# Four stationary operands moved by 32 to 256 bytes in SBUF

**Trace summary.** One profiled execution on the slowest core, in us unless ns is written; L12 is line 12 of the kernel. 1 busy time (PEld: TensorE's weight loads), 2 busy tenths in 40 slices (PEclk: granted clock), 3 DMA queues, 4 the chain that ended last, 5 costly groups with the idle time before them and its releaser, 6 DMA issues.

```text
span 1442.4 us, 17116 instructions
## 1 busy us (share of the span) xinstructions
PE 1417.3 (98%) x6598; PEld 1172.9 (81%) x6598; DVE 874.1 (61%) x813; ACT 710.0 (49%) x723; POOL 74.8 (5%) x91
## 2 busy tenths in 40 slices
PE   7999999999999999999999999999999999999997
PEld 6788888878888888888888878888888878888886
DVE  6869686776454766674644584544674546654536
ACT  4674765545443457553543463443543445453424
POOL 0000000010000200110000110000202101000001
PEclk9999999999999999899999999999999999999999
DMA  9746554465464553355554464655463533654541
GB/s 394 291 150 255 191 178 161 170 240 216 156 232 146 203 184 120 143 185 194 194 188 183 179 235 173 216 188 184 170 218 132 208 142 127 238 179 170 196 184 44
DMA packets 40380, 272.51 MB, mean 189 GB/s; under 512 B 4609, under 2 KB 5505, under 8 KB 8706
## 3 DMA queue, kind: packets, MB, share of 16 engines
q1 hardware_dynamic: 36864, 261.65, 49.9%
q10 hardware_dynamic: 3458, 10.04, 2.1%
HBM read 270.62 MB, written 1.05 MB: 188 GB/s over the span
## 4 chain that ended last, share of the span: by engine, by line
PE 89%; DVE 4%; DMA 3%; ACT 2%; issue 1%; POOL 1%; SPq 0%; ACTq 0%; DVEq 0%; POOLq 0%
PE acc L2114 27%; PE acc L2116 27%; PE acc L2115 27%; PE turn L2167 4%; DVE wlo L1202 2%; DMA raw<-in_units 2%; DMA mod_raw<-in_units 1%; PE aux L2527 1%; ACT whi L422 1%; DMA gpost<-in_norm_g 1%; PE aux L2652 0%; PE turn L2316 0%; DMA gpost<-in_g_final 0%; DVE h L1272 0%; DVE xn L1256 0%
## 5 line engine op out<-in xcount | busy, mean ns | idle before, releaser
L1202 DVE TENSOR_TENSOR wlo<-raw,whi 128x2048 fp32r<-128x2048 f32 x233 | 532.8, 2297 | 261.1 <-ACT whi L422 261.0
L2114 PE MATMUL acc<-whi,feed_hi 128*128 128x512 f32 (+1 forms) x1496 | 595.5, 398 | 4.2 <-DVE wlo L1202 4.2
L2116 PE MATMUL acc<-whi,feed_lo 128*128 128x512 f32 (+1 forms) x1496 | 582.9, 390 | 0.0
L2115 PE MATMUL acc<-wlo,feed_hi 128*128 128x512 f32 (+1 forms) x1496 | 582.2, 389 | 0.0
L422 ACT ACTIVATE whi<-raw 128x2048 fp32r<-128x2048 f32 x233 | 445.2, 1916 | 259.0 <-PE acc L2116 243.4
L2114 PEld LDWEIGHTS acc<-whi,feed_hi 128*128 128x128 f32 x1496 | 281.8, 188 | 65.1 <-DVE wlo L1202 6.6
L2116 PEld LDWEIGHTS acc<-whi,feed_lo 128*128 128x128 f32 x1496 | 281.4, 188 | 59.8
L2115 PEld LDWEIGHTS acc<-wlo,feed_hi 128*128 128x128 f32 x1496 | 281.9, 188 | 55.7 <-issue 1.2
L2114 PE MATMUL acc<-whi,hid_hi 128*128 128x512 f32 x352 | 138.0, 392 | 0.0
L2116 PE MATMUL acc<-whi,hid_lo 128*128 128x512 f32 x352 | 137.1, 389 | 0.0
L2115 PE MATMUL acc<-wlo,hid_hi 128*128 128x512 f32 x352 | 137.0, 389 | 0.0
(11 more groups left out here) (338 smaller groups left out, 890.1 us busy)
## 6 DMA issues: line engine op xcount, KB each, us to landing
raw<-in_units SPq DMA_DIRECT2D x237, 1024.0 KB, 4.9
mod_raw<-in_units SPq DMA_DIRECT2D x6, 1024.0 KB, 10.7
gpost<-in_norm_g ACTq DMA_DIRECT2D x8, 512.0 KB, 5.0
gpre<-in_norm_g ACTq DMA_DIRECT2D x6, 512.0 KB, 6.2
mod_more<-in_units SPq DMA_DIRECT2D x2, 1024.0 KB, 23.3
h<-in_x SPq DMA_DIRECT2D x2, 512.0 KB, 10.0
w_ax<-in_w_ax SPq DMA_DIRECT2D x1, 1024.0 KB, 26.5
bgate<-in_b_gate SPq DMA_DIRECT2D x1, 1024.0 KB, 27.8
```

Of the source, the lines that this page charges most:

```text
L1202: dve.tensor_tensor(wlo[:, u % RING, :], raw[:, u % RING, :], whi[:, u % RING, :].bitcast(F32), ALU.subtract).then_inc(lo_ready, 1)
L2114: pe.matmul(out, xh, wh, start=first, stop=False)
L2115: pe.matmul(out, xh, wl, start=False, stop=False)
L2116: return pe.matmul(out, xl, wh, start=False, stop=last)
```

**Old kernel.**

| what | value |
|---|---|
| time, median of 3 runs | 1444.58 us (1439.11 to 1445.05) |
| span of the profiled execution | 1442.4 us |
| TensorE busy, matmuls | 1417.3 us (98%) |
| TensorE busy, weight loads | 1172.9 us (81%) |
| VectorE / ScalarE busy | 874.1 us (61%) / 710.0 us (49%) |
| mean granted clock of TensorE | 0.995 of full speed |
| one conversion of a unit, ScalarE / VectorE | 1916 ns / 2297 ns, 233 of each |

**Reference program.**

```python
proj = h @ w_in[l]
...
def swiglu(x, w_in, w_out):
    gate, up = jnp.split(x @ w_in, 2, axis=-1)
    return (jax.nn.silu(gate) * up) @ w_out
...
mix = odd_mixer(u, odd_w_in[j], odd_w_out[j], ret_onorm_g[j], cos_c, sin_c)
h = h + rmsnorm(mix, g[3])
h = h + 0.5 * rmsnorm(swiglu(rmsnorm(h, g[4]), ffn2_w_in[i], ffn2_w_out[i]), g[5])
```

**Modification.** Some running offsets are advanced, so that `feed_hi` and `feed_lo` start 64 and 192 bytes further on than before, and all that follows them 256 bytes. In the feed-forward stages `hid_hi` starts a further 32 bytes and `hid_lo` a further 96 bytes on. All else is as it was: the instructions, their order, their waits and the shapes.

```diff
         xn = sb("xn", [P, TOK, D])
+        base[0] += 64
         feed_hi = sb("feed_hi", [P, KC, SEQ], F32R)
+        base[0] += 128
         feed_lo = sb("feed_lo", [P, KC, SEQ], F32R)
+        base[0] += 64
         g_at = base[0]
...
         pp = [sb("pp0", [P, TOK, D]),
               placed("pp1", [P, TOK, D], F32, pp1_at)]
+        base[0] += 32
         hid_hi = sb("hid_hi", [P, FF_CHUNKS, SEQ], F32R)
+        base[0] += 64
         hid_lo = sb("hid_lo", [P, FF_CHUNKS, SEQ], F32R)
```

**Effect.** The edit cost 1.2% of the run time.

| | before | after |
|---|---|---|
| time, median | 1441.84 us (4 runs, 1439.08 to 1445.05) | 1459.91 us (4 runs, 1459.1 to 1460.24) |
| span of the profiled execution | 1442.4 us | 1458.2 us |
| TensorE busy with matmuls | 1417.3 us | 1435.2 us |
| TensorE idle (span less busy) | 25.1 us | 23.0 us |

The ratio is 1.012, with a 95% interval of 1.0097 to 1.0142: the kernel became slower by 18 us. The four times of the kernel before stand in two pairs, near 1,439 and near 1,445 us, and at the faster pair the difference is 21 us. Of the 15.8 us by which the span grew, TensorE's busy time took 17.9 and gave 2.1 back as less idle time.

The account below looks back on a forecast made before the run. TensorE, busy 98% of the span, was taken as the bound. The sum was 5,544 loads x 0 ns, with writes moving the end two or three microseconds either way: 1,443.5 us predicted, range 1,437 to 1,449 us.

Parts of the forecast that it names:

- What bounds the kernel: Whole kernel: TensorE, busy 98% of the span, is the bound; only its matmul starts or waits between stages matter.
- Two different remainders already show the same load and the same rhythm: Feed and hid stretches: if the weights' remainder is not 128, differing placements already run alike, within half a nanosecond.
- 5,544 x 0 ns: Weight loads reading the moved bytes: 5,544 of them, each expected to cost nothing more after the move.
- A slower weight load: Loads off their boundary: 512 bytes take 235 ns, past the 227 ns slot, giving 1,489 us; slower by over 0.5%: 8%.
- The load has 38 ns in hand, so a few nanoseconds stay hidden: Each matmul slot: the 188 ns load has 38 ns to spare, so a few nanoseconds more or less do not show.
- The 13 ns above 213: Each matmul start: if a load and moving-read address clash, removal gives 72 us, 1,372 us; faster by over 0.5%: 13%.
- The writes into the moved arrays: About 96 ScalarE and 96 VectorE writes, mostly beside TensorE: could move the end two or three microseconds either way.

**Why the prediction was wrong.**

**What bounds the kernel: right.** It said that TensorE's rhythm of starts sets the end. TensorE is 98% busy before and after, and its busy time, 1417.3 to 1435.2 us, carries the whole loss of the profiled pair.

**"Two different remainders already show the same load and the same rhythm": this step failed.** The prediction compared a stretch that reads the feed arrays (226.8 ns from start to start) with one that reads the hid arrays (226.3 ns), and took them for two different placements, so that a shift of the arrays would cost nothing. It kept an "if": the remainder of the weights (what is left of their start address after division by 256) might be 128 too, as that of the hid arrays is. It is. The weight ring starts at byte 1,152, and 1,152 modulo 256 is 128, so in the kernel before all six operands of the main matmuls stood at one remainder and the two stretches were the same case twice. Their equal rows could show nothing of a change that sets them apart. From there the term "5,544 x 0 ns" followed; the traces give about 5,500 x 4.4 ns = 24 us, of which the changed kernel's profiled execution got 5 us back by staying at the full clock and 2 us by less idle time.

**The main cause of the loss, shown:** TensorE starts its matmuls of 512 columns 227.4 ns apart on average when the stationary operands and the moving weights begin at the same remainder by 256 bytes, and 231.8 ns apart as the change places them. With the weights moved by the same 64 bytes as the stationary operands (all six at 192) the kernel took 1439.86 us, the time of before, at 227.5 ns. With the stationary operands moved alone, all to 0, it took 1464.9 us, at 232.6 ns. With only wlo moved, and every stationary operand where it was, it took 1463.36 us, at 232.0 ns. With only the hid operands placed as in the change it took 1448.53 us: 232.2 ns in the stretches that read them, 227.7 ns in the others.

**A slower weight load, the forecast's way to "slower": right side, wrong mechanism and size.** It supposed that a load of 512 bytes off its boundary would grow from 188 to 235 ns and outlast its slot, the time from one matmul's start to the next one's, for 1,489 us. No run shows such a growth: the loads still take 188 ns, and stationary operands on a multiple of 256 were about as slow as any (232.6 ns). The load is not too long for its slot; the slot itself grows by 4 to 6 ns. The measured placements with distances of 32, 64 and 128 bytes cost nearly the same, 232.5 to 233.3 ns, if hi and lo stand together.

**"The load has 38 ns in hand, so a few nanoseconds stay hidden": true of the load, and no answer.** The time between two starts is set by neither the load's 188 ns nor the moving operand's 213 ns alone: it grew while the load's duration stayed.

**The 13 ns above 213: none of the placements tried takes them away.** The prediction named 1,372 us as the gain if these nanoseconds came from a clash of addresses between load and moving read. None of the seven other placements came under 227.4 ns; the common remainder, which the change gives up, is the best of them. The Trainium skill's page "TensorE: Matmul & The Clock Gate", section "Step-by-step: what each phase is for", has 215.7 ns for 512 columns back to back at the full clock; this case's float32r matmuls, each with its own load, do not reach it: 226.3 to 226.8 ns in undisturbed stretches. The same section of the Trainium skill gives TensorE two independent read ports, one for the moving operand and one for the weight load, so that a load takes no read bandwidth from the running matmul. Taken at its word, where one lies should not matter to the other, and the runs disagree: with the stationary operands moved alone, 227.4 became 232.6 ns, and with the weights moved along it was 227.5. Whether the two reads meet at a port is not shown.

**The writes into the moved arrays, "two or three microseconds either way": nothing.** The ScalarE write into hid_hi took 550 ns before and 549 after, the VectorE write into hid_lo 641 and 641. The writes into whi and wlo are not the partner either: in the changed kernel hid slots during which VectorE wrote no wlo and ScalarE no whi are 232.4 ns long on average, those beside both 231.7 ns.

**What stays open.** Why unequal remainders cost 4 to 6 ns. With only wlo moved all three kinds of slot grew to about 232 ns. With only the lo operands moved the slots ahead of their matmul and behind it grew by different amounts (feed stretches: 229.2 and 234.7 ns). The account "the load of the next stationary operand meets the moving reads of this matmul" is only argued; taken by itself it would leave slots untouched that did grow. Distances under 32 bytes were not tried. That the remainder counts by 256 bytes, and not by a larger number, can be read from the addresses: in the kernel before, whi starts at byte 33,920, feed_hi at 115,840 and hid_hi at 162,176. By 512 bytes the first two leave 128 and the third 384, and the two stretches are still equally fast. A period of 128 bytes or a part of them is ruled out too, as a distance of 128 cost 5 ns. The few matmuls with 256 columns, 48 of the feed product, went the other way: their starts came 119.7 ns apart before and 113.8 ns in the changed kernel (46 pairs). It is worth 0.3 us here, and why is not known.

**What to carry to other kernels.**

In a stream of float32r matmuls with 512 columns, where TensorE is the bound and each has its own weight load, give the stationary arrays and the moving arrays one common remainder by 256 bytes, and check it whenever an array is inserted ahead of them: here the loss is 1.2 to 1.9% in the kernels that touch both feed and hid products, and neither a wait nor a longer weight load shows it. Look for it in the distance between starts; the recorded durations of the matmuls grow with it, by 3 to 6 ns of some 390. And before two stretches of a trace are used as a natural experiment, work out the value that is supposed to differ between them: the addresses were one subtraction away, and the "if" in the argument was the argument.

**What the runs showed of the hardware.**

- TensorE's rhythm depends on how its operands' addresses stand to each other: 226.3 to 226.8 ns undisturbed with all at one remainder, 227 to 235 ns by kind of slot otherwise, at the full clock of 2.4 GHz. The common place may be 128 or 192; a stationary place of 0 helps nothing while the weights are at 128.
- Moving only one of the two moving operands (wlo) costs nearly as much, +24 us, as moving all four stationary ones to 0, +26 us.
- The kernel before, in its profiled execution, falls to 1.2 GHz for some 10 us near 586 us of its span, where matmuls with 64 columns follow 1.6 us of idle time of TensorE. The kernel with all operands at 192 shows the same dip; the profiled executions of the slower kernels ran that place at 2.4 GHz. The dip costs 5.1 us, and the times of the kernel before agree with it: of its 20 executions beside the experiments, 14 took 1,438.8 to 1,440.3 us at a mean granted clock of 0.999, and 6 took 1,443.6 to 1,445.7 us at 0.994 to 0.996. Four of the slower kernels have executions of both kinds too, at about 1,445.4 and 1,451.8 us with the hid half alone. So the placement alone does not decide whether the dip comes. That it is at the same place in the executions without a profile is likely and not shown.
